# A transformer step with routed experts: a block's ids, gates and normed input kept in SBUF, and expert rows placed at other points between heads and routing

**Profile.** The page is one execution under the profiler, slowest core; times in us unless marked ns, Lnnn a source line. Parts: engine busy times, 40 slices in busy tenths (PEclk is TensorE's granted clock), DMA queues, the critical chain, the costliest instruction groups (busy, mean ns, idle before and its releaser), DMA issues. The chain is left out here.

```text
span 5134.2 us, 34522 instructions
## 1 busy us (share of the span) xinstructions
PE 2998.4 (58%) x9560; PEld 1557.9 (30%) x9560; DVE 3429.4 (67%) x6877; ACT 633.6 (12%) x1577; POOL 2831.8 (55%) x2837
## 2 busy tenths in 40 slices
PE   7646866366366546557564577646554653664454
PEld 1333444234133223311232234423322331341111
DVE  1255667776786867773568556668686777869765
ACT  0101020120021111000111011112111101200000
POOL 1116645376566656644654465436664664765775
PEclk8778868688677768778777787777776886876667
DMA  8447789799899989989897778869998998998998
GB/s 328 164 163 249 259 326 349 278 372 387 306 401 353 365 343 357 390 320 372 318 383 272 288 244 322 308 254 404 351 373 333 360 399 305 404 355 308 378 393 336
DMA packets 439839, 1690.09 MB, mean 329 GB/s; under 512 B 53120, under 2 KB 66496, under 8 KB 427568
## 3 DMA queue, kind: packets, MB, share of 16 engines
q0 software_dynamic: 370528, 1353.39, 68.9%
q1 hardware_dynamic: 69120, 334.49, 16.7%
HBM read 1660.02 MB, written 33.95 MB: 330 GB/s over the span
## 5 line engine op out<-in xcount | busy, mean ns | idle before, releaser
L571 PE MATMUL ps<-ring,diag 128*128 128x512 f32 x1456 | 869.2, 742 | 829.2 <-ACT diag L545 732.0
L502 POOL DMA_INDIRECT ring<-in_peer_u,eid_s x728 | 790.4, 1086 | 528.1 <-DVE dots L603 297.2
L502 POOL DMA_INDIRECT ring<-in_peer_v,eid_s x728 | 743.3, 1021 | 429.1 <-PE ps L571 189.5
L502 POOL DMA_INDIRECT W<-in_peer_v,eid_s x552 | 570.9, 1034 | 330.5 <-issue 124.1
L571 PE MATMUL ps<-W,diag 128*128 128x512 f32 x1104 | 614.8, 695 | 228.3 <-DMA W<-in_peer_v,eid_s 156.2
L603 DVE CUSTOM_DVE_ANT_0 ring<-ring,ps 128x1024 f32<-128x1024 f32 x552 | 659.8, 1216 | 127.1 <-DMA ring<-in_peer_u,eid_s 124.6
L603 DVE CUSTOM_DVE_ANT_0 W<-W,ps 128x1024 f32<-128x1024 f32 x552 | 657.8, 1216 | 113.1 <-DMA W<-in_peer_u,eid_s 111.5
L571 PEld LDWEIGHTS ps<-ring,diag 128*128 128x128 f32 x1456 | 321.0, 235 | 1290.1 <-issue 1115.3
L502 POOL DMA_INDIRECT W<-in_peer_u,eid_s x552 | 547.8, 992 | 263.4 <-issue 126.2
L613 DVE SCALAR_TENSOR_TENSOR acc<-ring,wsel,acc 128x1024 f32<-128x1024 f32 x364 | 474.4, 1303 | 109.8 <-DMA ring<-in_peer_v,eid_s 77.2
L613 DVE SCALAR_TENSOR_TENSOR acc<-W,wsel,acc 128x1024 f32<-128x1024 f32 x276 | 355.5, 1288 | 51.0 <-DMA W<-in_peer_v,eid_s 26.1
(11 more groups left out here) (212 smaller groups left out, 3194.3 us busy)
## 6 DMA issues: line engine op xcount, KB each, us to landing
W<-in_w_q SPq DMA_DIRECT2D x40, 2048.0 KB
W<-in_w_ada SPq DMA_DIRECT2D x24, 2048.0 KB
W<-in_w_out SPq DMA_DIRECT2D x10, 4096.0 KB, 30.8
W<-in_w_in SPq DMA_DIRECT2D x16, 2048.0 KB, 11.3
ring<-in_peer_u,eid_s POOLq DMA_INDIRECT x728, 8.6
ring<-in_peer_v,eid_s POOLq DMA_INDIRECT x728, 6.6
toep<-mod_rows SPq DMA_DIRECT2D x20, 512.0 KB, 8.9
aux<-mod_rows SPq DMA_DIRECT2D x19, 512.0 KB, 10.3
```

Of the source, the lines that this page charges most:

```text
L502: pool.indirect_dma_start(slot(E, r), None, a["peer_u"] if kind == "u" else a["peer_v"], bass.IndirectOffsetOnAxis(ap=eid_s[:, h % 4, k:k ...
L571: last = pe.matmul(acc_ps[:, c * 512:(c + 1) * 512], diag[:, (E.by_pe[r] - 1) % DIAGS, :], slot(E, r)[:, c * 512:(c + 1) * 512], start=Fal ...
```

**Starting point.**

| what | value |
|---|---|
| time, three runs | 5131.2 us median, 5123.02 to 5132.25 |
| the profiled execution | 5136.05 us, span 5134.2 us, granted TensorE clock 0.759 |
| DVE busy | 3429.4 us (67%) |
| PE busy | 2998.4 us (58%) |
| POOL busy | 2831.8 us (55%) |
| ACT busy | 633.6 us (12%) |
| DMA queues | gathers 1353.39 MB, 68.9% of 16 engines' span; plain transfers 334.49 MB, 16.7% |
| HBM | 1660.02 MB read, 33.95 MB written, 330 GB/s over the span |
| one gather to landing | 4.0 / 7.5 / 30.8 us (least, median, most) |
| copy of 128x16 ids on POOL | 267 ns mean |

**Computes.**

```python
def peer_ffn(h, p):
    ...
    def one_block(xb):
        q = (xb @ p['peer_w_q']).reshape(TOKEN_BLOCK, PEER_HEADS, 2, PEER_HALF)
        s = jnp.einsum('thpd,pnd->thpn', q, p['peer_sub_keys'], preferred_element_type=jnp.float32)
        sv, si = lax.top_k(s, PEER_TOPK)
        cand = (sv[:, :, 0, :, None] + sv[:, :, 1, None, :]).reshape(TOKEN_BLOCK, PEER_HEADS, PEER_TOPK * PEER_TOPK)
        cid = (si[:, :, 0, :, None] * PEER_N_KEYS + si[:, :, 1, None, :]).reshape(TOKEN_BLOCK, PEER_HEADS, PEER_TOPK * PEER_TOPK)
        fv, fi = lax.top_k(cand, PEER_TOPK)
        eid = jnp.take_along_axis(cid, fi, -1)
        gate = jax.nn.softmax(fv, -1)
        act = jax.nn.gelu(jnp.einsum('thkd,td->thk', p['peer_u'][eid], xb, preferred_element_type=jnp.float32))
        return jnp.einsum('thk,thkd->td', (gate * act).astype(xb.dtype), p['peer_v'][eid])
    return lax.map(one_block, xt).reshape(B, L, D)

def trunk_layer(x, cond, p, token_mixer):
    sh1, sc1, g1, sh2, sc2, g2 = modulation(cond, p['w_ada'], p['b_ada'])
    outs, state = token_mixer(x * (1 + sc1) + sh1, p)
    x = layer_norm(ALPHA * x + g1 * merge_groups(outs, p['out_norm_g'], p['w_out']), p['ln1_g'], p['ln1_b'])
    x = layer_norm(ALPHA * x + g2 * peer_ffn(x * (1 + sc2) + sh2, p), p['ln2_g'], p['ln2_b'])
    return x, state
```

**Modification.** The ids, the gates and the normed input of a routed block are no longer stored in DRAM and loaded again. ACT copies the normed input (`ob`) to `x2e` in the routing step; at the next step's start POOL copies the ids and, after half of the first gathers, the gates. In the tail, DVE's rows up to `TAIL[0]` move ahead of the scaling by the roots, those up to `TAIL[3]` into the layer norm between its statistics and the use of the root (`meanwhile`), and the numbers in `SHARES` change. POOL comes to its first root after `A_END - HEAD_SHARE` instead of `A_END`, and to its second after `TAIL[1]` instead of `TAIL[2]`. PE transposes the normed input before its rows up to `TAIL[3]`.

```diff
--- before.py
+++ after.py
@@ -64,8 +64,8 @@
 
 
 SHARES = {
-    8: (9, (8, 16, 24, 40), 8, 9),
-    4: (7, (16, 32, 40, 52), 14, 8),
+    8: (9, (8, 28, 34, 40), 8, 9),
+    4: (7, (14, 36, 44, 52), 14, 8),
     5: (5, (16, 32, 36, 44), 20, 8),
 }
 
@@ -140,12 +140,9 @@
 
 
         x_dram = nc.dram_tensor("x_state", [NBLK, P, D], F32).ap()
-        x2_dram = nc.dram_tensor("x2_state", [NBLK, P, D], F32).ap()
         mod_dram = nc.dram_tensor("mod_rows", [DEPTH, 2, MOD, P], F32).ap()
         spill_dram = nc.dram_tensor("spill_state", [NBLK, P, SP_COLS], F32).ap()
-        eid_dram = nc.dram_tensor("expert_ids", [NBLK, P, NSEL], U32).ap()
         toep_dram = nc.dram_tensor("bias_rows", [DEPTH, P, H * NDR * GRID_W], F32).ap()
-        gate_dram = nc.dram_tensor("gate_state", [NBLK, P, NSEL], F32).ap()
 
 
         W = sb("W", [P, W_COLS])
@@ -399,12 +396,14 @@
         def of_block(ap, b):
             return ap[ds(b, 1), :, :].rearrange("b p n -> (b p) n")
 
-        def layer_norm(link, dve, x, g, b_, out, stats, agg, var, rs, var_sem, pow_sem, pow_n):
+        def layer_norm(link, dve, x, g, b_, out, stats, agg, var, rs, var_sem, pow_sem, pow_n, meanwhile=None):
 
             for i in range(2):
                 link(dve.bn_stats(stats[:, i, :], x[:, i * 512:(i + 1) * 512]))
             link(dve.bn_aggr(agg[:, :], stats[:, :, :].rearrange("p a n -> p (a n)")))
             dve.tensor_scalar_add(var, agg[:, 1:2], EPS).then_inc(var_sem, 1)
+            if meanwhile is not None:
+                meanwhile()
             dve.wait_ge(pow_sem, pow_n)
             link(dve.tensor_scalar(x, x, agg[:, 0:1], rs, ALU.subtract, ALU.mult))
             link(dve.tensor_tensor(x, x, g, ALU.mult))
@@ -417,11 +416,8 @@
 
         def experts_sync(sp, E):
             if E is not None and E.begin:
-                sp.dma_start(eid_e[:, :], of_block(eid_dram, E.block)).then_inc(ids_in, 16)
                 if E.ended is not None:
                     last_sum_in(sp, E.layer, E.ended, ended_tiles)
-                sp.dma_start(x2e[:, :], of_block(x2_dram, E.block)).then_inc(e_in, 16)
-                sp.dma_start(gates_e[:, :], of_block(gate_dram, E.block)).then_inc(e_in, 16)
 
         def last_sum_in(sp, layer, block, tiles):
 
@@ -483,7 +479,9 @@
                 return lambda share: None, lambda: None
             at = [0]
             if E.begin:
-                pool.wait_ge(ids_in, 16)
+
+                pool.tensor_copy(eid_e[:, :], eid[:, :]).then_inc(ids_in, 1)
+                pool.wait_ge(ids_in, 1)
 
             def gather_until(n):
                 while at[0] < min(n, len(E.order)):
@@ -504,6 +502,9 @@
                         bass.IndirectOffsetOnAxis(ap=eid_s[:, h % 4, k:k + 1], axis=0)).then_inc(gath[r % E.slots], 16)
                     at[0] += 1
 
+            gather_until(E.slots // 2)
+            if E.begin:
+                pool.tensor_copy(gates_e[:, :], gates[:, :]).then_inc(e_in, 1)
             gather_until(E.slots)
 
             def rows(share):
@@ -517,8 +518,6 @@
 
         def experts_x2_to_psum(act, E):
             if E is not None:
-                if E.begin:
-                    act.wait_ge(e_in, 32)
                 act.copy(x2_ps, x2e[:, :]).then_inc(x2_copied, 1)
 
         def experts_scalar(act, E):
@@ -586,9 +585,9 @@
                     kind, h, k = E.order[r]
                     if r == 0 and in_psum:
                         dve.wait_ge(x2_copied, 1)
-                    if r == 0 and E.begin:
-                        dve.wait_ge(e_in, 32)
                     if kind == "v" and k == 0:
+                        if h == 0 and E.begin:
+                            dve.wait_ge(e_in, 1)
 
                         if h >= 2:
                             dve.wait_ge(diag_done, (h - 1) * TOPK // BY_PE)
@@ -1131,18 +1130,14 @@
                     sp.dma_start(of_block(x_dram, b), xs[:, :]).then_inc(stored, 16)
 
                     sp.wait_ge(x2_done, 1)
-                    sp.dma_start(of_block(x2_dram, b), ob[:, :]).then_inc(stored, 16)
                     for c in range(Q_PIECES):
                         if c >= Q_BUFS:
 
                             sp.wait_ge(q_done, c - Q_BUFS + 1)
                         lay(w_q[c].rearrange("p k n -> p (k n)"), a["w_q"][L, c, :, :], piece_in[c])
                     lay(skT, a["skT"][L, :, :, :], piece_in[Q_PIECES])
-                    sp.wait_ge(route_done, 2)
-                    sp.dma_start(of_block(eid_dram, b), eid[:, :]).then_inc(stored, 16)
-                    sp.dma_start(of_block(gate_dram, b), gates[:, :]).then_inc(stored, 16)
                     experts_sync_end(sp, E)
-                    sp.wait_ge(stored, 64)
+                    sp.wait_ge(stored, 16)
 
                 @block.tensor
                 def _(pe):
@@ -1189,14 +1184,15 @@
                         for k in range(KD):
                             last = pe.matmul(bank(2 + c), hT[:, k, :], w_out[:, k, c * 512:(c + 1) * 512], start=(k == 0), stop=(k == KD - 1))
                         if c == 0:
-                            rows(TAIL[1])
+                            rows((TAIL[0] + TAIL[1]) // 2)
                     last.then_inc(y_done, 1)
-                    rows(TAIL[3])
+                    rows(TAIL[2])
 
                     pe.wait_ge(x2_done, 1)
                     for k in range(KD):
                         last = pe.transpose(ps[:, k * P:(k + 1) * P], ob[:, k * P:(k + 1) * P], ident[:, :])
                     last.then_inc(x2T_done, 1)
+                    rows(TAIL[3])
                     pe.wait_ge(x2T_sb, 1)
 
                     for i in range(Q_PIECES):
@@ -1257,7 +1253,7 @@
                             act.copy(prT[:, i % 2, 0:lat], near(i, lat))
                         act.copy(prT[:, i % 2, (nk - 1) * P:nk * P], far(i, 1)).then_inc(prT_sb, 1)
                         rows(i * HEAD_SHARE + HEAD_MID)
-                    rows(A_END)
+                    rows(TAIL[0])
                     act.wait_ge(oT_done, 1)
                     act.copy(hflat, ps[:, 0:KD * P]).then_inc(oT_sb, 1)
                     rows(TAIL[3])
@@ -1265,6 +1261,10 @@
                     act.wait_ge(x2_done, 1)
                     act.wait_ge(x2T_done, 1)
                     act.copy(hflat, ps[:, 0:KD * P]).then_inc(x2T_sb, 1)
+
+                    if E is not None:
+                        act.wait_ge(x2_copied, 1)
+                    act.copy(x2e[:, :], ob[:, :])
                     for i in range(Q_PIECES):
                         c = i
                         rows(before(i))
@@ -1292,11 +1292,11 @@
                             rows(HEAD_MID)
                             experts_gpsimd_ended(pool, E)
                         rows(i * HEAD_SHARE)
-                    rows(A_END)
+                    rows(A_END - HEAD_SHARE)
                     pool.wait_ge(var_done, 1)
                     pool.tensor_tensor(rstd[:, :], ve[:, :], neg_half[:, :], ALU.pow).then_inc(rstd_done, 1)
                     rows(TAIL[0])
-                    rows(TAIL[2])
+                    rows(TAIL[1])
                     pool.wait_ge(var_done, 2)
                     pool.tensor_tensor(rstd[:, 0:1], ve[:, 0:1], neg_half[:, 0:1], ALU.pow).then_inc(rstd_done, 1)
                     for i in range(12):
@@ -1373,23 +1373,22 @@
                                                         op0=ALU.mult, op1=ALU.add, accum_out=small[:, g:g + 1])
                     link(last)
                     dve.tensor_scalar(ve[:, :], small[:, 0:4], 1.0 / GW, EPS, ALU.mult, ALU.add).then_inc(var_done, 1)
+                    rows(TAIL[0])
                     dve.wait_ge(rstd_done, 1)
                     for g in range(4):
                         o = ob[:, g * GW:(g + 1) * GW]
                         last = dve.scalar_tensor_tensor(o, o, rstd[:, g:g + 1], og_bc[:, g * GW:(g + 1) * GW], ALU.mult, ALU.mult)
                     last.then_inc(on_done, 1)
-                    rows(TAIL[0])
                     rows(TAIL[1])
                     dve.wait_ge(y_done, 1)
                     link(dve.tensor_tensor(xa, ps[:, 2 * 512:4 * 512], bc[:, 0, :], ALU.mult))
                     link(dve.scalar_tensor_tensor(xa, xs[:, :], ALPHA, xa, ALU.mult, ALU.add))
                     rows(TAIL[2])
                     layer_norm(link, dve, xa, bc[:, 1, :], bc[:, 2, :], xs[:, :], st12, mv, ve[:, 0:1], rstd[:, 0:1],
-                               var_done, rstd_done, 2).then_inc(xnew_done, 1)
+                               var_done, rstd_done, 2, lambda: rows(TAIL[3])).then_inc(xnew_done, 1)
                     dve.wait_ge(xnew_done, 1)
                     link(dve.tensor_tensor(ob, xs[:, :], sc2_bc, ALU.mult))
                     dve.tensor_tensor(ob, ob, sh2_bc, ALU.add).then_inc(x2_done, 1)
-                    rows(TAIL[3])
                     for i in range(4):
                         rows(ROUTE[i])
```

**Effect.** Faster: a run takes 1.4% less time than it did.

The changed kernel took 5063.51 us in the median (5056.69 to 5070.69) against 5131.41 us of the kernel before timed beside it: 67.9 us less, ratio 0.9863 with a 95% interval of 0.985 to 0.9876. The profiled executions have spans of 5134.2 us before and 5060.3 us after.

The account below looks back on a forecast made before the run. DMA was taken to bound the step around the stretch between heads and routing, VectorE late routing. Moved rows 50, traffic 20 and block starts 15 us off 5131 gave 5046 us, range 4985 to 5105.

Parts of the forecast that it names:

- DMA is the limit around the tail: Between heads and routing, DMA share falls to 0.73 and 0.86; its 11 us lost count, not VectorE's 26.
- Half of the 11 us comes back: Between heads and routing, 5 to 6 us of lost transfer time return in each of nine steps, 50 us.
- Fewer bytes and no wait for the ids: 1.31 MB less traffic in each of ten blocks, counted 20 us; 1.5 us at ten block starts, 15 us.
- The terms add up: Over the whole kernel, tail, traffic and block-start gains sum: 5131 - 50 - 20 - 15 = 5046 us.
- The strongest way to slower: Projection, w_q's load and scores come some 8 us later in nine steps, 5165 us; slower, chance 0.07.
- VectorE is full in late routing: Late in routing VectorE is busy 48.9 of 50 us and the DMA share drops to 0.89.

**Why the prediction was right, and which of its terms was mis-sized.**

The forecast was 5046 us, 4985 to 5105, and faster; measured were 5063.5 us. The direction, the range and the main mechanism held. The main cause of the measured 67.9 us is that the DMA engines, which set the time of a step with 256 rows up to its scores, idle less between heads and routing and carry less: in the 72 us before the normed x is stored their share rose from 0.87 to 0.96, the scores came after 307.2 us of the step instead of 316.6, and VectorE's 120 us behind them stayed as they were. The time did not show where VectorE's waits had been. With only the ids, gates and normed input kept on the chip, the normed x was stored 239.4 us into such a step, with the rows moved as well 238.9; but from that store to the issue of routing's last load it took 43.2 us without the moved rows and 37.7 with them.

- **DMA is the limit around the tail, so its lost transfer time counts, and not VectorE's 26 us of waits.** This held. In the seven kernels whose steps were cut this way about 120 us follow the scores, and before them 119 to 122 MB are moved (lengths times GB/s, means of the six steps). With ids, gates and normed input on the chip, moving the rows raised the DMA share in the 72 us from 0.88 to 0.96, which is 6 us of transfer time, and the scores came 6.1 us earlier. With the shares of the tail alone put back (8, 8, 8 and 16 rows between the same points instead of 8, 20, 6 and 6), as many rows were done before the normed input, but the DMA share there fell to 0.80 and the kernel took 5149.9 us, 86 us more than the changed one.

- **Half of the 11 us comes back in each of nine steps with rows, 50 us.** This is the term that was mis-sized, and the step that failed in it is the count. With the ids, gates and normed input on the chip already, the moved rows brought 5100.7 - 5063.5 = 37 us. Each of the six steps with 256 rows gained 433.2 - 427.1 = 6.1 us, against 5 to 6 forecast, which makes up these 37 us. The three steps with fewer rows gained nothing: up to the store of the normed x the two with four heads of experts took 152.2 and 154.5 us before, 154.0 and 158.1 after, and the one with five 124.5 and 129.3. The wait had been read in a step with 256 rows and was taken to be the same in the others. In these three VectorE had waited 2.9 to 3.5 us for the first root and not 10.4, and the change left the wait for the output projection in place: 9.5, 10.1 and 9.1 us before, 9.6, 9.4 and 10.8 after. The DMA share in the 72 us went from 0.74 to 0.72, from 0.72 to 0.69 and from 0.99 to 0.94. That the size in each 256-row step came out is in part luck: "half" was worked out from nothing, and with the ids, gates and normed input still going through DRAM the moved rows brought only 436.9 - 433.8 = 3.1 us in such a step.

- **Fewer bytes and no wait for the ids, 20 + 15 = 35 us.** With this half of the change alone the kernel gained 32 us (5100.7 us, interval of the ratio 0.9925 to 0.9959). At the start of the second 256-row step the block's first gather is issued 0.84 us after the step's first transfer instead of 2.22; at ten starts that would be 14 us (an estimate), close to the 15 forecast. Bytes and ids were not run apart.

- **The terms add up.** They did not: keeping things on the chip alone gains 32 us and moving the rows alone 12, together 68. The 23 us beyond the sum are known to about 13 us, by the intervals of the three ratios. The forecast took the moved rows as worth the same with or without the other half. They open a wait that was covered before. In the kernel before, TensorE reached the transposes of the normed input only after one expert row whose weight VectorE makes later, and by the time they were done the first piece of `w_q` had landed. With the rows moved the transposes come at once, the products with `w_q` wait for that piece, and the store of the normed input was issued just ahead of it. With the rows moved and the store kept they begin 17.6 us after the store of x, without it 13.5. The store alone, put back into the changed kernel, cost 24 us, and the products began 17.1 us after the store of x instead of 14.0 in the mean of six steps. The Trainium skill's "DMA: Bandwidth & Descriptors", section "Two DMAs through the same engine are not ordered", says that within one queue of one DMA engine descriptors start in order. The trace agrees: the later piece of `w_q` was late by 3.4 us in the first of these steps behind a store that nothing read.

- **The strongest way to slower: rows before the scaling and a later second root push routing back.** It did not occur. In the first 256-row step the scaling came 189.6 us after the step's start instead of 194.9 (191.3 with things kept on the chip alone, 193.6 with the rows moved alone), so eight rows fitted in ahead of it, in what had been a wait of 10.4 us for the root; and VectorE waited 0.46 us for the second root instead of 3.94.

- **VectorE is full in late routing.** This held. Behind the scores it is busy 116 of 120 us in both kernels, and at the same distance from the scores the DMA share is 0.89 in both. So nothing of the lead is lost there and nothing is added: the whole gain of a step is made ahead of the scores.

What stays open: the store's 24 us are of the size of the 23 joint ones, but the loads of the normed input and gates at the step's start were not put back by themselves. The store's bytes are worth 1.3 us and the delay was about 3 in the mean; how much of it is the order in the queue and how much the gathers that share the full DMA engines was not run apart. With transposes first and no row moved, where the same store stood ahead of `w_q` but the DMA share was 0.85, the products began 12.3 us after the store of x, which points to a full DMA as the condition for the delay. The last step, of rows alone, differs by 8.9 us between the two spans though the kernel with the moved rows alone has the old instructions in it and takes 349.4 us there; nothing was found that explains it.

**What to carry to other kernels.**

Cut a stage at the point where its limit changes hands. Here it is the scores: DMA ahead of them, VectorE behind. A change ahead is worth the limiting resource's idle time that it removes, read in every kind of step and not in one, and independent work goes where that resource would run dry, in the amount that covers the wait. In the tail of this kernel, sixteen rows in the wait for the second root (4 us) and eight in the wait for the projection, which then lasted 12 us more, took 86 us longer than six and twenty.

A wait that becomes first makes things dear that were free. Before a load that the next stage waits for, nothing should stand in its queue that can come later; and an order that looks better on one engine (transposes first) is to be followed to the buffers that it keeps taken, as the 57 us show by which the kernel before became slower with its transposes put first.

**What the runs showed that was not expected.**

With a 512 KB store issued just ahead of the load of `w_q`, the first product with `w_q` began 3.4 us later (16.9 us after the store of x instead of 13.5; about 3 us in the mean of six steps). At the 403 GB/s of that window its bytes are worth 1.3 us. Ten such stores cost 24 us of the kernel's time. In each of the seven kernels cut at these points the part of the 256-row step behind the scores took 119.9 or 120.3 us in the mean, however the DMA share before it stood.

Two changed numbers that hold back four expert rows on TensorE until it is in the products with `w_q` made the kernel 57 us slower: one slot of the ring, released late, kept GpSimd from issuing any gather for 15.5 us.
